# Half of the expert weights converted to bfloat16 into a DRAM scratch tensor ahead of the expert stage

**Trace summary.** One profiled execution on the slowest core, in us unless ns is written; L12 is line 12 of the kernel. 1 busy time (PEld: TensorE's weight loads), 2 busy tenths in 40 slices (PEclk: granted clock), 3 DMA queues, 4 the chain that ended last, 5 costly groups with the idle time before them and its releaser, 6 DMA issues.

```text
span 7274.1 us, 75432 instructions; the slowest of 8 cores (7166.4 to 7274.1 us)
## 1 busy us (share of the span) xinstructions
PE 4803.0 (66%) x23078; PEld 2307.9 (32%) x23494; DVE 3084.4 (42%) x5062; ACT 2130.9 (29%) x3368; POOL 445.3 (6%) x483
## 2 busy tenths in 40 slices
PE   0105676757658889998636666766657677767676
PEld 0103333333323334443322333332323333333332
DVE  3444454555533332211435444444434444444454
ACT  0013554445627778610121111111111111111111
POOL 0000000000000000011001110010010100111010
PEclk9999787868879999999868888887878888888888
DMA  7553113321210001277308986897988986999795
GB/s 200 199 184 104 55 54 92 95 67 58 67 33 17 5 17 12 25 73 118 60 22 141 152 141 108 125 141 108 140 138 128 156 144 118 139 161 157 131 141 129
DMA packets 524735, 755.88 MB, mean 104 GB/s; under 512 B 134640, under 2 KB 448496, under 8 KB 511856
## 3 DMA queue, kind: packets, MB, share of 16 engines
q0 software_dynamic: 469040, 531.03, 48.1%
q1 hardware_dynamic: 54976, 216.19, 8.9%
HBM read 1210.70 MB, written 12.87 MB: 168 GB/s over the span
## 4 chain that ended last, share of the span: by engine, by line
PE 47%; DMA 19%; issue 14%; DVE 11%; ACT 6%; PEldq 1%; DVEq 1%; ACTq 0%; PEld 0%; POOLq 0%; SPq 0%; POOL 0%
PE psum L1461 12%; PE psum L481 8%; DMA idle<-e_bias 8%; PE psum L1415 7%; DMA arena<-w_ada 3%; PE psum L925 3%; PE psum L927 3%; PE psum L912 3%; DMA arena<-w_in 3%; PE psum L1444 2%; DVE arena L438 2%; PE psum L1397 2%; DVE arena L1448 2%; PE psum L1062 2%; ACT arena L436 2%
## 5 line engine op out<-in xcount | busy, mean ns | idle before, releaser
L481 PE MATMUL psum<-arena 128*128 128x512 bf16 (+1 forms) x3549 | 902.1, 414 | 255.4 <-DVE arena L554 104.6
L1461 PE MATMUL psum<-arena 128*128 128x512 bf16 x4094 | 955.2, 391 | 22.5 <-issue 7.4
L1465 DVE TENSOR_TENSOR arena<-arena,psum 128x512 f32<-128x512 f32 x1120 | 760.5, 687 | 231.2 <-PE psum L1461 229.2
L1415 PE MATMUL psum<-arena 128*128 128x512 bf16 x2977 | 699.3, 393 | 17.3 <-ACT arena L1400 10.6
L1397 PE MATMUL psum<-arena 128*128 128x128 bf16 x1520 | 176.9, 307 | 799.6 <-issue 444.0
L1419 ACT ACT_TABLE_LOAD x92 | 118.0, 1283 | 1757.2 <-PE psum L1415 1757.2
L915 ACT ACTIVATE arena<-psum 128x512 bf16<-128x512 f32 x1024 | 603.2, 597 | 99.9 <-PE psum L912 48.1
L481 PEld LDWEIGHTS psum<-arena 128*128 128x128 bf16 (+1 forms) x3648 | 381.9, 107 | 730.5 <-issue 394.1
L1461 PEld LDWEIGHTS psum<-arena 128*128 128x128 bf16 x4192 | 420.8, 101 | 551.2 <-issue 96.2
L925 PE MATMUL psum<-arena 128*128 128x512 bf16 x1012 | 400.1, 395 | 101.7 <-ACT arena L915 99.8
L1444 PE MATMUL psum<-arena 128*128 128x512 bf16 x1503 | 397.2, 424 | 76.2 <-DVE arena L1433 72.1
(11 more groups left out here) (177 smaller groups left out, 5485.8 us busy)
## 6 DMA issues: line engine op xcount, KB each, us to landing
arena<-w POOLq DMA_DIRECT2D x192, 2048.0 KB, 27.8
arena<-w_ada SPq DMA_DIRECT2D x128, 768.0 KB, 4.6
arena<-xr SPq DMA_DIRECT2D x78, 1024.0 KB, 5.2
arena<-w_in POOLq DMA_DIRECT2D x15, 2048.0 KB, 14.5
arena<-w_in POOLq DMA_DIRECT2D x32, 512.0 KB, 6.5
arena<-xr SPq DMA_DIRECT2D x16, 512.0 KB, 5.0
arena<-tabB SPq DMA_DIRECT2D x64, 128.0 KB, 2.0
arena<-w_b_up POOLq DMA_DIRECT2D x16, 512.0 KB, 6.6
```

The lines of the kernel that those rows point to most:

```text
L481: ins = e.matmul(po[0:n, :], lhsT=hT_ap[:, k, 0:n], rhs=wv[:, k, :], start=(k == 0), stop=(k == 15))
L1415: ins = e.matmul(pbank(bank), lhsT=xgT[g][:, k, :], rhs=wv_[:, k, :], start=(k == 0), stop=(k == 15))
L1461: ins = e.matmul(pbank(b), lhsT=sel[:, j * 128:(j + 1) * 128], rhs=y_[:, cs], start=(n_ == 0), stop=(n_ == len(parts) - 1))
L1465: P.op("dve", lambda e, b=b, j=j, cs=cs: e.tensor_tensor(out=x1[:, j, cs], in0=x1[:, j, cs], in1=pbank(b), op=ALU.add), reads=[PB[b]], wri ...
```

**Starting point.**

| | before |
|---|---|
| time, median of 3 runs | 7281.87 us (7280.61 to 7330.18) |
| profiled execution: time; span of its slowest core | 7275.73 us; 7274.1 us |
| spans of the 8 cores | 7166.4 to 7274.1 us |
| TensorE busy; VectorE; ScalarE; GpSimd | 66%; 42%; 29%; 6% |
| chain that ended last, by engine | PE 47%, DMA 19%, issue 14%, DVE 11%, ACT 6% |
| DMA queue of GpSimd's issues (software_dynamic) | 531.03 MB, 48.1% of 16 engines' span |
| DMA queue of SyncE's issues (hardware_dynamic) | 216.19 MB, 8.9% |
| read from and written to HBM | 1210.70 MB and 12.87 MB |

**Reference program.**

```python
def moe(h, w_router, e_bias, w1, w3, w2, ws1, ws3, ws2):
    t = h.reshape(b * s, d)                       # d = 2048
    scores = jax.nn.sigmoid((t @ w_router).astype(jnp.float32))
    ...                                           # 4 of 8 groups, then 8 of 64 experts: top_e, wts
    gate = jnp.sum(jax.nn.one_hot(top_e, N_EXPERTS, dtype=jnp.float32) * wts[..., None], axis=1)

    def expert_block(args):
        tb, gb = args
        a = jnp.einsum('td,edf->tef', tb, w1)     # w1, w3: (64, 2048, 512) float32
        u = jnp.einsum('td,edf->tef', tb, w3)
        hid = jax.nn.silu(a) * u * gb[..., None]
        return jnp.einsum('tef,efd->td', hid, w2) # w2: (64, 512, 2048) float32
    ...
    shared = (jax.nn.silu(t @ ws1) * (t @ ws3)) @ ws2
    return (routed.reshape(n_tok, d) + shared).reshape(b, s, d)
```

**Change tried.** A DRAM tensor `wcast` takes bfloat16 copies of the weights of the 32 experts with odd numbers, 96 tensors. Each copy is one DMA from DRAM to DRAM that GpSimd issues, and that converts. They are issued in step with the front: 28 over the 53 key tiles of mixer A, 20 over the 32 key tiles of mixer B, 48 over the 1,024 steps of mixer B's attention; `after` makes GpSimd wait for the tile or step in question. In the expert stage the loads of odd experts read `wcast` by DMAs that SyncE issues; those of even experts stay as they were.

```diff
@@ -99,7 +99,7 @@
 
     NDSEM = {"sp": 24, "pool": 24}
 
-    def dma(self, eng, sem, out, in_, reads=(), writes=(), fn=None, own=None):
+    def dma(self, eng, sem, out, in_, reads=(), writes=(), fn=None, own=None, after=()):
         reads = list(reads)
         writes = list(writes)
         sem = own
@@ -107,7 +107,7 @@
             i = self.dpool_i.get(eng, 0)
             self.dpool_i[eng] = i + 1
             sem = "%s_d%d" % (eng, i % self.NDSEM[eng])
-        wl = self._waits(eng, reads, writes)
+        wl = self._waits(eng, reads + list(after), writes)
         prev = self.cnt.get(sem, 0)
         if prev > 0 and self.waited[eng].get(sem, 0) < prev:
             self.waited[eng][sem] = prev
@@ -221,6 +221,23 @@
     out_d = nc.dram_tensor("out", [NT, D], F32, kind="ExternalOutput").ap()
     h2_d = nc.dram_tensor("h2rows", [NT, HROW], I16).ap()
     idle_d = nc.dram_tensor("idle", [2, NE], F32).ap()
+    early = [(x, part) for x in range(NE) if x % 2 == 1 for part in range(3)]
+    wc_d = nc.dram_tensor("wcast", [len(early), 128, 8192], BF16).ap()
+    t_wc = [T("wc%d" % i) for i in range(len(early))]
+    early_i = [0]
+
+    def cast_early(upto, after):
+        while early_i[0] < min(upto, len(early)):
+            i = early_i[0]
+            early_i[0] += 1
+            x, part = early[i]
+            if part < 2:
+                src = (w1, w3)[part][x].rearrange("(k p) n -> p k n", p=128)
+                dst = wc_d[i].rearrange("p (k n) -> p k n", n=512)
+            else:
+                src = w2[x].rearrange("(f p) n -> p f n", p=128)
+                dst = wc_d[i].rearrange("p (f n) -> p f n", n=2048)
+            P.dma("pool", "dw", dst, src, writes=[t_wc[i]], after=after)
     for i in range(2):
         P.idle["pool_g%d" % i] = (idle_d[i:i + 1], ebias_d)
 
@@ -619,6 +636,7 @@
     pta_t = [T("pta%d" % i) for i in range(3)]; exa_t = [T("exa%d" % i) for i in range(3)]
     alias([t_accO, t_accZ] + t_qaT + pta_t + exa_t, [t_acc] + stg_t)
 
+    a_tiles = [0]
     units = []
     for u in range(4):
         units.append((2, [(cl, 0, 1) for cl in range(4 * u, 4 * u + 4)]))
@@ -715,6 +733,8 @@
                             P.op("dve", lambda e, h=h: e.tensor_copy(out=kaT[:, h, kpos:kpos + n], in_=tp[:, h, 0:n]),
                                  reads=[pt], writes=[t_ka[ii]])
                     transpose_heads(kb, n, kbt, evk)
+                    a_tiles[0] += 1
+                    cast_early(a_tiles[0] * 28 // 53, [t_ka[ii]])
                 ktiles.append(((Ak1, Ak2), Bk, Ck))
                 tix += 1
         run_pipeline(ktiles)
@@ -852,6 +872,7 @@
                     P.op("dve", lambda e, h=h: e.tensor_copy(out=kbT[:, h, j * 128:(j + 1) * 128], in_=tp[:, h, :]),
                          reads=[pt], writes=[t_kb[j]])
             transpose_heads(kb, 128, kbt, evk)
+            cast_early(28 + (j + 1) * 20 // 32, [t_kb[j]])
         kvtiles.append((None if own else (Ab1, Ab2), Bb, Cb))
     htmp_addr[0] = RING_ADDR[2]
     alias([t_htmp], [ring_t[2]] + prev_kv_tiles + [t_accO, t_accZ] + t_qaT)
@@ -946,6 +967,7 @@
             if si + 2 < len(steps):
                 issue_S(si + 2)
             issue_PV(si)
+            cast_early(48 + (kvh * 256 + si + 1) * 48 // 1024, [ptb_t[si % 4]])
             if si % 14 == 7 and inter_ops:
                 inter_ops.pop(0)()
         while inter_ops:
@@ -1242,6 +1264,12 @@
         li = ring_i[0]
         x, part = li // 3 - 1, li % 3
         if x >= NE:
+            return
+        if (x, part) in early:
+            i = early.index((x, part))
+            off, t = wslot()
+            P.dma("sp", "dx", V(off, [128, 8192]), wc_d[i], reads=[t_wc[i]], writes=[t])
+            wts[(x, part)] = V(off, [128, 16, 512] if part < 2 else [128, 4, 2048]), t
             return
         src = ((ws1, ws3, ws2) if x < 0 else (w1[x], w3[x], w2[x]))[part]
         if part < 2:
```

**Forecast.** In the expert stage, transfers were taken as closest to a limit, GpSimd's queue filling 86.1% of the stretch. From 7,282 us, minus 295 for the expert stage plus 130 for the front, it predicted 7,115 us, range 6,970 to 7,290.

**After the run.** Change in run time: +2.7%.

The changed kernel took 7,555.52 us in the median of its runs, with 7,281.24 us before beside it; in some executions of either kernel four of the eight cores run at a lower granted clock and take longer, so the ratio is formed from the others and is 1.0268 with a 95% interval of 1.0222 to 1.0314. The change costs 2.7%. The profiled execution took 7,455.51 us (span 7,454.0 us), against 7,275.73 us before.

A forecast was written before the change was run, and what follows sets the result against it.

The forecast's parts named there:

- the term for the front: Front: weight loads behind a copy in GpSimd's queue cost 15 to 25 us each, about 110 us; slower row loads may add 20.
- A copy was priced at the 14.4 us: Front: 96 copies at a converting load's 14.4 us take 1,380 us, fitting transfer engines a third busy or less.
- The rival that came true: Mixer B: copies over 25 us pile up, weight loads wait, costing 400 to 500 us; near 7,430 us; slower by over 1%: 0.16.
- The gain: Expert stage: 295 us less, about 245 us from waits for gathered rows and some 50 us from clock and branches.
- The first mechanism: Expert stage: halving GpSimd's queue work removes four fifths of TensorE's 305 us wait for gathered rows, about 245 us.
- The second part: Expert stage: some 50 us more as TensorE's clock recovers and branches are fetched beside less traffic.
- Reloads were priced at 7 us: Expert stage: a reloaded bfloat16 tensor of 2 MB takes some 7 us of the transfer engines.

**Why the prediction was wrong.**

**The main cause.** The change was forecast at 7,115 us (6,970 to 7,290) and measured 2.7% slower than before, because copies stood ahead of the front's weight loads in GpSimd's program: the loads went out late, and where copies had piled up they stood behind a backlog in GpSimd's queue as well. TensorE waited 361 us for weights in the front, where it had waited 14 us, and the expert stage began 374 us later; the gain there was 194 us. With the copies alone, read by nobody, the expert stage began 370 us late and took no less than before; with the reload alone it gained 208 us. With 63 copies instead of 96, stopped well before each time at which the front needs weights, those waits were 17 us, the expert stage began 28 us late, and the ratio to the kernel before turned from 1.0268 to 0.9815.

**The step that failed** is the term for the front: "At a copy or a load's length each, 15 to 25 us, that is about 110 us", and 20 us for slower row loads. It took one copy to be ahead of each load, and the load to go out on time; the waits grew by 347 us. Two numbers behind that were off. A copy was priced at the 14.4 us of a converting load into on-chip memory; in a row it took 19.3 us at the end of attention and 23.4 us beside mixer B's key tiles, where input rows are loaded too. And the pace was taken as an average, one copy in about 20 us, where the copies are issued in step with the kernel's progress: every 14 us in the last quarter of attention's steps, which run faster as no query matmuls stand between them, and every 19.5 us (20 copies from 1,715.6 to 2,086.5 us) beside the key tiles. At both places the queue fell behind. Beside the key tiles a copy's time to landing grew from 19.4 to 95.3 us, at the end of attention from 32.4 to 97.1 us, and the next load waited for the backlog: TensorE waited 105.8 us at mixer B's first queries and 120.4 us at the gates instead of 15 to 25. With half the copies at half the pace the waits were 134 us in all, about what the term had: it described a front without a backlog.

**Late issue.** The prediction saw the queue but not the program ahead of it. GpSimd issues in order, and each copy waits for a step of the front, so a load that comes after the copies in the program can't be issued when its slot falls free. Before the change, the queries' weights of the third head group went out 196 us after attention began, 54 us ahead of their first matmul; with it, they went out 245 us after, right behind a copy and 6 us before TensorE asked for them. They landed in 44.6 us, and the wait was 38.9 us. Sent 54 us ahead and landing in the same time, they would have cost no wait; that is an estimate. With the copies issued by ScalarE, where such loads went out 105 us ahead (attention was slower there), they took 72.3 us to land and TensorE waited for none. At the gates the first load went out 214 us before the end of attention before the change, and at its end with it. With half the copies at half the pace, where none piled up, it still went out there, and TensorE waited 41.5 us: about a third of the 120.4 us needs no backlog. At mixer B's first queries it is mostly the queue: the load went out 2.8 us after TensorE asked for it (9 us ahead of that before the change), and landed in 102.9 us, where it had landed in 13.8. The exact shares were not taken apart; stopping the copies well before each need removed both.

The Trainium skill, "DMA: Bandwidth & Descriptors", section "Queues, rings and completion order", says in its paragraph on the queues of SyncE and ScalarE that on each transfer engine descriptors are consumed in ring order, though a later one may finish its write first. The trace shows the like for GpSimd's queue: the gates' load, issued 0.7 us after the last copy, lands 100.5 us after its issue, 4 us after that copy.

**The rival that came true.** The other side was given as copies of over 25 us that pile up in mixer B and end near 7,430 us. The pile was the right mechanism, if not the whole one, and the profiled execution took 7,455.5 us; the threshold was wrong, since 19.3 us is enough where copies are issued every 14, and 23.4 where they are issued every 19.5. That the time came so close is in part luck: that forecast had 400 to 500 us for the front and a gain of 295 us, and 374 and 194 us were measured.

**The expert stage.** The gain was put at 295 us, of which 245 us from shorter waits for gathered rows and 50 us from the clock and the branches. The first mechanism was right and was mis-sized: those waits fell from 328 to 139 us, by 189 us, or 0.58 of them and not four fifths. What is left still stands behind the loads of the even experts, which land in 19.1 us each in the gathers' queue; that reading is argued, not tested. With the reload alone, and no copies to speak of, the gain was 208 us, so the front had not eaten it. The second part came to little: TensorE's waits at the branches went from 444.0 to 415.9 us, and a `combine` matmul took 391 ns before and 392 ns after, though the granted clock of the stage rose from 0.82 and 0.85 of the 2.4 GHz level (its two halves) to 0.84 and 0.87.

**What held.** Reloads were priced at 7 us of the engines and took 5.8 us; GpSimd's queue fell from 86.1% to 49.1% of the stage.

**What to carry to other kernels.**

Background transfers that are issued in step with compute must be paced by the fastest stretch of that compute, and priced by what one takes when they follow each other, not by the average pace and the price of a lone one. Before they are put into a queue that other loads use, list the points at which such a load is needed, and stop the background work early enough for the load to go out, and land, in time. Pace alone was not enough here: at half the pace nothing piled up in attention, and the kernel still took 7,330.1 us, where the fastest run before took 7,267.2; there, loads still went out too late. With 66% of the copies, stopped in time, 2.7% slower became 1.9% faster (0.9774 to 0.9855 of the time before). Total busy share doesn't show the danger; look at how the time to landing grows from one issue to the next.

**What the hardware showed that was not expected.**

A converting copy from DRAM to DRAM (4 MB read, 2 MB written) landed in a median of 14.6 us where copies were spread out (half the copies, during attention, on the slowest core), but took 19.3 us each where they followed each other at the end of attention (core 0; all eight cores run this program), 6.3 MB in 19.3 us, or 326 GB/s for the core.

The Trainium skill, "DMA: Bandwidth & Descriptors", section "Specifications", gives about 358 GB/s as the limit of HBM for one core. The 326 GB/s lie close below it, and a copy by itself, 6.3 MB in 14.6 us or 431 GB/s, lies above it; that fits memory shared by cores that don't all copy at once, but no run here tried one core alone.

An engine that issues transfers can be held at the issue. With the copies on ScalarE, at 85.1% of the transfer engines' time during attention, one issue lasted up to 41.5 us where 0.55 us is the median, and attention, whose exponentials ScalarE computes, grew from 895 to 1,260 us.

The Trainium skill, "DMA: Bandwidth & Descriptors", section "Issuing engines are not separate DMA queues", says that transfers run on the same 16 engines and interleave whoever starts them. The trace agrees: with the copies on ScalarE, weight loads on GpSimd's queue landed in a median of 58.7 us, no sooner than the 51.8 us behind copies in their own queue.
